# The second feed-forward matrix as seven half-size block products, in three of four blocks

## The diff under test

In the first three of a layer's four blocks, the eight tiles of the second matrix are taken as four pairs. The weight pair (1024 x 256) is cut into 2 x 2 by alternate 128-row tiles and the two 128-column halves, the hidden features into 2 x 2 by alternate tiles and the two 256-token halves, and each pair is computed by seven products of half the size in every direction (`product`) instead of eight, with sums and differences of weight quarters (`sums_raw`, `fourth_raw`, split into `EH`, `EL` and the fourth slot of `blocks_of`) and of token quarters (`token_raw`, split into `TH`, `TL`). Partial results that several outputs share are copied from bank to bank by ScalarE (`chain_copy`), and VectorE adds five pieces to the residual. One more product opens `u`, and two of a pair's products are 512 columns wide, so that they open a whole bank.

ScalarE takes the relu unscaled and squares it. The norm's factor is left out of the hidden features: the residual is multiplied by the mean square in the first block (`rescale` with `res_rstd`), and by `rstd` squared (`nt`) in the last block, which keeps the old form. The diff, cut to its core (the waits of `first_halves_hi`, `first_halves_lo`, `last_quarter_hi`, `last_quarter_lo` and `third_sum`, `fourth_sum` are left out: they split the two left quarters of a weight pair, the lower right one, and make one 512-column sum each; for pairs 1 to 3 of a block the lower right low part is GpSimd's):

```diff
+        TH, TL = sb("TH", [P, 4, 768], F32R, c=a3), sb("TL", [P, 4, 768], F32R, c=a3)
+        EH = sb("EH", [P, 2, 1536], F32R, c=a3)
+        sb("over_cs", [P, 1792], c=a3)
+        EL = sb("EL", [P, 2, 1536], F32R, c=a3)
...
+        def blocks_of(w, t):
+            return w[:, t % 4:t % 4 + 2, :].rearrange("p a (h n) -> p (a h) n", h=2)
+        def quarters(t):
+            return raw[:, t // 2 % 2, :].rearrange("p (k j i c) -> p j i k c", k=4, j=2, i=2)
+        def corners(t):
+            return raw[:, t // 2 % 2, :].rearrange("p (k y c) -> p y k c", k=4, y=4)[:, 0::3]
+        def four(ap):
+            return ap.rearrange("p (k c) -> p k c", k=4)
+        def strip(q):
+            first = plan["ff", 0][1] % 2
+            return U[:, first, 0:256], U[:, 1 - first, 0:256], Z[:, 1024 * (q % 2):1024 * (q % 2) + 1024], T[:, 0:256]
...
+                def sums_hi_of(q, b, i):
+                    t = t0 + 8 + 2 * q
+                    act.wait_ge(weight_sums, b * 12 + (w0 + 3 * q + i + 1))
+                    if i == 0:
+                        dst, src = EH[:, q % 2, 0:1024], sums_raw[:, q % 2, 0:1024]
+                    elif i == 1:
+                        dst, src = EH[:, q % 2, 1024:1536], sums_raw[:, q % 2, 1024:1536]
+                    else:
+                        dst, src = blocks_of(WH, t)[:, 3], fourth_raw[:]
+                    a.activation(dst, src, ACT.Copy).then_inc(sums_hi, 1)
+                def chain_copy(q, b, i):
+                    p1, u, z, _ = strip(q)
+                    act.wait_ge(chain_done, b * 8 + (c0 + 2 * q + i + 1))
+                    if i == 0:
+                        dst, src = u, p1
+                    else:
+                        dst = z.rearrange("p (a h n) -> p a h n", a=2, h=2)[:, :, 1]
+                        src = u.unsqueeze(1).broadcast_to([P, 2, 256])
+                    a.activation(dst, src, ACT.Copy).then_inc(chain_copied, 1)
...
+                w0, c0, u0, m0 = 12 * SEVENS * l, 8 * SEVENS * l, 8 * BLOCKS * l, count["mh"]
+                def ff_sevens(b, first=False):
+                    for i in range(8):
+                        kp = i // 2
+                        if i < 6:
+                            conv(t0 + i + 2, b)
+                        if i == 5:
+                            sums_hi_of(0, b, 0)
+                            sums_hi_of(0, b, 1)
+                        elif i == 6:
+                            first_halves_hi(t0 + 8, b, (psum_done, b * 16 + (r0 + 6)))
+                        elif i == 7:
+                            sums_hi_of(0, b, 2)
+                            last_quarter_hi(t0 + 8, b, r0 + 6)
+                        if first and i == 0:
+                            stat(plan["ff_stat", l])
+                        act.wait_ge(psum_done, b * 16 + (r0 + i + 1))
+                        act.wait_ge(result_taken, b * 16 + (r0 + i))
+                        if not first or i >= 2:
+                            act.wait_ge(relu_squared, b * 8 + (u0 + i - 1))
+                            act.wait_ge(second_hi_ready, b * 8 + (m0 + i - 1))
+                        a.activation(tb[:, i % 2, :], U[:, (r0 + i) % 2, :], ACT.Relu).then_inc(result_taken, 1)
+                        act.wait_ge(result_taken, b * 16 + (r0 + i + 1))
+                        a.activation(sq[:, i % 2, :], tb[:, i % 2, :], ACT.Square).then_inc(relu_squared, 1)
+                        if i % 2 == 0:
+                            act.wait_ge(token_sums, b * 12 + (w0 + 3 * kp + 1))
+                            a.activation(XH[:, i, :], sq[:, 0, :], ACT.Copy).then_inc(second_hi_ready, 1)
+                        else:
+                            a.activation(XH[:, i, :], tb[:, 1, :], ACT.Square).then_inc(second_hi_ready, 1)
+                            act.wait_ge(token_sums, b * 12 + (w0 + 3 * kp + 3))
+                            a.activation(TH[:, kp, :], token_raw[:, kp, :], ACT.Copy).then_inc(token_hi, 1)
+                    for q in range(4):
+                        t = t0 + 8 + 2 * q
+                        chain_copy(q, b, 0)
+                        if q < 3:
+                            sums_hi_of(q + 1, b, 0)
+                            sums_hi_of(q + 1, b, 1)
+                            first_halves_hi(t + 2, b, (psum_done, b * 16 + (r0 + 8 + 2 * q)))
+                            chain_copy(q, b, 1)
+                            sums_hi_of(q + 1, b, 2)
+                            last_quarter_hi(t + 2, b, r0 + 8 + 2 * q)
+                        else:
+                            conv(t + 2, b)
+                            chain_copy(q, b, 1)
+                            conv(t + 3, b)
+                ff_sevens(0, first=True)
+                with act.Fori(1, SEVENS) as b:
+                    ff_sevens(b)
                 ff_block(BLOCKS - 1, last=True)
+                count["mh"] += 8 * BLOCKS
...
+                if keep is not None:
+                    v.tensor_copy(keep, Z[:, c0:c1])
...
+                def rescale(kt, by, base):
+                    if base or kt:
+                        dve.wait_ge(rescaled, 16 * l + base + kt)
+                    v.tensor_tensor(xT[:, kt, :], xT[:, kt, :], by[:, 0:S], ALU.mult).then_inc(rescaled, 1)
+                w0, h0, k0 = 12 * SEVENS * l, 4 * SEVENS * l, 4 * SEVENS * l
+                def corner_sums(q, b):
+                    t = t0 + 8 + 2 * q
+                    dve.wait_ge(raw_landed[t // 2 % 2], b * 64 + 16 * (t // 4 + 1))
+                    if q >= 2:
+                        dve.wait_ge(psum_done, b * 16 + (r0 + 8 + 2 * q - 2))
+                    shared = quarters(t)[:, 0, 1].unsqueeze(1).broadcast_to([P, 2, 4, P])
+                    out_ = sums_raw[:, q % 2, 0:1024].rearrange("p (j k c) -> p j k c", j=2, k=4)
+                    v.tensor_tensor(out_, corners(t), shared, ALU.subtract).then_inc(weight_sums, 1)
...
+                def sums_lo_of(q, b, i):
+                    t = t0 + 8 + 2 * q
+                    if i == 0:
+                        dve.wait_ge(sums_hi, b * 12 + (w0 + 3 * q + 2))
+                        dve.wait_ge(weight_sums, b * 12 + (w0 + 3 * q + 3))
+                        hi, lo_, src = EH[:, q % 2, :], EL[:, q % 2, :], sums_raw[:, q % 2, :]
+                    else:
+                        dve.wait_ge(sums_hi, b * 12 + (w0 + 3 * q + 3))
+                        hi, lo_, src = blocks_of(WH, t)[:, 3], blocks_of(WL, t)[:, 3], fourth_raw[:]
+                    v.tensor_tensor(lo_, src, hi.bitcast(F32), ALU.subtract).then_inc(sums_lo, 1)
...
+                def token_tile(i, b):
+                    kp = i // 2
+                    c0, c1 = slice(0, 256), slice(256, 512)
+                    dve.wait_ge(relu_squared, b * 8 + (u0 + i + 1))
+                    if i % 2 == 0:
+                        v.tensor_tensor(sq[:, 0, c1], sq[:, 0, c0], sq[:, 0, c1], ALU.subtract).then_inc(token_sums, 1)
+                    else:
+                        v.tensor_tensor(token_raw[:, kp, c0], sq[:, 1, c1], sq[:, 0, c1], ALU.subtract).then_inc(token_sums, 1)
+                    dve.wait_ge(second_hi_ready, b * 8 + (m0 + i + 1))
+                    v.tensor_tensor(XL[:, i, :], sq[:, i % 2, :], XH[:, i, :].bitcast(F32), ALU.subtract).then_inc(second_ready, 1)
+                    if i % 2:
+                        dve.wait_ge(token_sums, b * 12 + (w0 + 3 * kp + 2))
+                        v.tensor_tensor(token_raw[:, kp, c1], sq[:, 1, c0], token_raw[:, kp, c0], ALU.subtract)
+                        v.scalar_tensor_tensor(out=token_raw[:, kp, 512:768], in0=token_raw[:, kp, c0], scalar=-1.0, in1=sq[:, 0, c0],
+                                               op0=ALU.mult, op1=ALU.subtract).then_inc(token_sums, 1)
+                def token_low(kp, b):
+                    dve.wait_ge(token_hi, b * 4 + (k0 + kp + 1))
+                    v.tensor_tensor(TL[:, kp, :], token_raw[:, kp, :], TH[:, kp, :].bitcast(F32), ALU.subtract).then_inc(token_lo, 1)
+                def add_first(q, b):
+                    dve.wait_ge(chain_copied, b * 8 + (2 * h0 + 2 * q + 1))
+                    p1, _, _, _ = strip(q)
+                    v.tensor_tensor(xT[:, 2 * q, 0:256], xT[:, 2 * q, 0:256], p1, ALU.add).then_inc(half_added, 1)
+                def add_right(q, b):
+                    _, _, _, e = strip(q)
+                    dve.wait_ge(fifth_done, b * 4 + (h0 + q + 1))
+                    right = xT[:, 2 * q:2 * q + 2, 256:512]
+                    v.tensor_tensor(right, right, e.unsqueeze(1).broadcast_to([P, 2, 256]), ALU.add).then_inc(half_added, 1)
+                def add_lower(q, b):
+                    dve.wait_ge(psum_done, b * 16 + (r0 + 8 + 2 * q + 2))
+                    _, _, z, _ = strip(q)
+                    v.tensor_tensor(xT[:, 2 * q + 1, 0:256], xT[:, 2 * q + 1, 0:256], z[:, 256:512], ALU.add).then_inc(half_added, 1)
+                def add_tops(q, b):
+                    _, _, z, _ = strip(q)
```

(269 more changed lines are left out.)

12 lines of the change are left out of this document (6 added, 6 removed).

## The computation

```
def rmsnorm_2(x, g):
    xf = x.astype(jnp.float32)
    y = xf * lax.rsqrt(jnp.mean(xf * xf, axis=-1, keepdims=True) + EPS) * g.astype(jnp.float32)
    return y.astype(x.dtype)
...
for l in range(DEPTH):
    ...
    h = rmsnorm_2(x, mlp_norm[l])
    u = jnp.square(jax.nn.relu(jnp.einsum('bsd,df->bsf', h, w_ff1[l])))
    x = x + jnp.einsum('bsf,fd->bsd', u, w_ff2[l])
```

## The kernel as it stood

| what | us |
|---|---|
| time, median of 3 runs (lowest to highest) | 1581.99 (1581.69 to 1582.69) |
| the profiled execution's own time | 1582.14 |
| its span in the profile | 1580.4 |
| TensorE busy | 1545.9 (98%) |
| VectorE busy | 898.6 (57%) |
| ScalarE busy | 699.1 (44%) |
| GpSimd busy | 158.2 (10%) |
| from 670 to 750 us, inside the first layer's feed-forward blocks: TensorE, VectorE, ScalarE busy | 80.00, 31.59, 21.72 of 80 |

### Its profile

How to read it: one execution, slowest core, us unless ns; L and a number is a source line. 1 busy time by engine, 2 the same in 40 slices (tenths; PEclk the granted TensorE clock), 3 DMA queues, 4 the chain that set the end, 5 groups by cost and what they waited for, 6 DMA issues and landing times.

```text
span 1580.4 us, 20932 instructions
## 1 busy us (share of the span) xinstructions
PE 1545.9 (98%) x7877; PEld 1263.2 (80%) x7877; DVE 898.6 (57%) x1494; ACT 699.1 (44%) x1189; POOL 158.2 (10%) x128
## 2 busy tenths in 40 slices
PE   9999999999999999999999999999999999999998
PEld 8766888877778788888888888778788888888886
DVE  6776558566765876534344355666785534344343
ACT  5556532545554864413223235563774423223232
POOL 4000222032000223000000011000223000000001
PEclk9999999999999999999999999999999999999999
DMA  6111223322212113332323323212112233323231
GB/s 187 62 54 40 94 81 107 107 94 80 80 54 81 54 54 94 107 107 81 107 83 103 106 80 107 81 54 74 61 54 81 89 98 107 95 91 106 80 106 53
DMA packets 127286, 135.62 MB, mean 86 GB/s; under 512 B 2458, under 2 KB 120804, under 8 KB 127204
## 3 DMA queue, kind: packets, MB, share of 16 engines
q1 hardware_dynamic: 126048, 133.18, 25.9%
q0 software_dynamic: 288, 1.05, 0.2%
q10 hardware_dynamic: 868, 0.31, 0.2%
HBM read 132.43 MB, written 2.10 MB: 85 GB/s over the span
## 4 chain that ended last, share of the span: by engine, by line
PE 82%; DVE 8%; ACT 4%; issue 4%; POOL 1%; DVEq 0%; ACTq 0%; POOLq 0%
PE U L1543 23%; PE U L1545 23%; PE U L1544 22%; PE U L1588 2%; PE U L1590 2%; PE U L1589 2%; DVE pr L998 1%; PE Z L1723 1%; PE Z L1738 1%; PE O L1790 1%; PE T L1763 1%; ACT tb L755 1%; PE O L1775 1%; DVE WL L947 1%; PE Z L1647 1%
## 5 line engine op out<-in xcount | busy, mean ns | idle before, releaser
L1543 PE MATMUL U<-XH,WL 128*128 128x512 f32 x976 | 386.7, 396 | 1.9 <-issue 1.9
L1545 PE MATMUL U<-XH,WH 128*128 128x512 f32 x976 | 380.9, 390 | 0.0
L1544 PE MATMUL U<-XL,WH 128*128 128x512 f32 x976 | 380.5, 390 | 0.0
L1543 PE MATMUL U<-MH,WL 128*128 128x512 f32 x848 | 336.8, 397 | 3.2 <-DVE tb L1404 1.7
L947 DVE TENSOR_TENSOR WL<-raw,WH 128x1024 fp32r<-128x1024 f32 x229 | 293.7, 1283 | 68.5 <-ACT WH L580 59.0
L580 ACT ACTIVATE WH<-raw 128x1024 fp32r<-128x1024 f32 x245 | 255.9, 1049 | 170.1 <-PE U L1545 167.7
L1545 PE MATMUL U<-MH,WH 128*128 128x512 f32 x848 | 330.6, 390 | 0.0
L1544 PE MATMUL U<-ML,WH 128*128 128x512 f32 x848 | 330.2, 389 | 0.0
L1543 PEld LDWEIGHTS U<-XH,WL 128*128 128x128 f32 x976 | 183.5, 188 | 44.7 <-issue 8.4
L1545 PEld LDWEIGHTS U<-XH,WH 128*128 128x128 f32 x976 | 183.5, 188 | 38.9
L1544 PEld LDWEIGHTS U<-XL,WH 128*128 128x128 f32 x976 | 183.7, 188 | 36.3 <-issue 0.2
(11 more groups left out here) (222 smaller groups left out, 1670.6 us busy)
## 6 DMA issues: line engine op xcount, KB each, us to landing
raw<-in_w_ff SPq DMA_DIRECT2D x64, 1024.0 KB, 5.3
raw<-in_w_in SPq DMA_DIRECT2D x24, 1024.0 KB, 5.1
raw<-in_attn_w_in SPq DMA_DIRECT2D x9, 1024.0 KB, 5.1
raw<-in_pool_w_in SPq DMA_DIRECT2D x8, 1024.0 KB, 5.3
raw<-in_w_o SPq DMA_DIRECT2D x8, 1024.0 KB, 5.1
raw<-in_attn_w_out SPq DMA_DIRECT2D x4, 1024.0 KB, 5.0
raw<-in_pool_w_out SPq DMA_DIRECT2D x4, 1024.0 KB, 5.0
xin<-in_x SPq DMA_DIRECT2D x2, 1024.0 KB, 6.4
```

Source lines behind the costliest of these rows:

```text
L1543: mm(o, wl, xh, start=first, stop=False, **kw)
L1544: mm(o, wh, xl, start=False, stop=False, **kw)
L1545: return mm(o, wh, xh, start=False, stop=last, **kw)
```

## Forecast, written ahead of the run

The prediction took TensorE to bound the feed-forward stages: 1582 us, less 11.3 saved over twenty-four pairs, plus 6 of first-pair waits in six blocks, gave 1577 us, range 1568 to 1590.

## Timing with the edit

About level: a run takes 0.23% more time than it did.

The changed kernel takes 1585.36 us (median of 16 runs, 1584.76 to 1586.29) against 1581.55 us for the kernel before beside it: a ratio of 1.0023, 95% interval 1.0016 to 1.0029. It is 3.81 us slower; 5 us faster was forecast.

What follows compares the result with a forecast made beforehand.

Steps and rivals of the forecast that it cites:

- A launch of 256 columns costs 0.120 us: TensorE, output pairs: 83 x 0.120 + 2 x 0.227 = 10.41 us instead of 10.88; twenty-four pairs save 11.3 us.
- the 12.5%: TensorE, output pairs: 12.5% fewer columns, said to give only 0.47 us a pair.
- VectorE's backlog: First pair of a block: VectorE's adds end at about 11.3 us instead of 10.41; 1.0 us waiting with restart, 6 us in all.
- the releaser that the forecast named: Second pair of a block: TensorE may start it only after the last of VectorE's first-pair adds, at about 11.3 us.
- All six blocks cost the same: First pair's wait on TensorE: some 0.9 us, 1.0 with the restart, counted alike in six blocks, 6 us.
- of the rescaling only the last block's needs a look: Last block: its rescaling fits under its 5.4 us tiles; no cost added.
- The strongest way to slower: Every pair: chained ScalarE-VectorE waits stretch it past 10.88 us, about 0.3 us beyond break-even, 1589 us; slower by over 0.2%: 0.22.
- The sum: Whole kernel: 1582 - 11.3 + 6 = 1577 us.

## Looking back

### Why the forecast went wrong, and which part of it held

The changed kernel is 3.81 us slower (1585.36 against 1581.55 us). The main cause is the eight multiplications of the residual by the mean square, 0.69 us each, which the change puts on VectorE in tiles 1 to 3 of the first block of each of the two layers. With them left out the kernel took 1576.52 us: they cost 8.84 us in all, and without them the change is a gain of 5 us.

- *A launch of 256 columns costs 0.120 us, so a pair of output tiles takes 10.41 us in place of 10.88.* Held: 0.120 us a launch, and 10.42 us for each of pairs two to four. That gives 0.46 us a pair, 24 x 0.46 = 11.0 us. The gain is small for two reasons. The columns fall by 9.4% and not by the 12.5% that the forecast named beside its sum: with the opener and the two wide products a pair has 83 x 256 + 2 x 512 = 22272 columns against 48 x 512 = 24576. And half the columns take more than half the time (0.120 against 0.227 us). By the Trainium skill, page "TensorE: Matmul & The Clock Gate", section "Back-to-back issue gap", the gap of an isolated product at full clock is about N / 2.4 + 2.5 ns; an estimate from it is 109 ns for 256 columns and 216 for 512. The traces, at a granted clock of 1.00, show 120 and 227, 5 to 10% more. For a sustained stream the same section gives about 131 ns for 512 columns; the 227 ns measured here do not agree with that, and the measurement decides.
- *In the first pair of each block TensorE waits about 1 us for VectorE's backlog, 6 us in six blocks.* Held in size: in the second block the first pair took 11.40 us, 0.98 more than the others, 5.9 us in six. The trace puts the wait down to a copy by ScalarE instead (0.63 us). With that copy made earlier the time was 1585.45 us, unchanged, and the wait stood before the last of VectorE's adds that the second pair needs. So the releaser that the forecast named stood behind the listed one: with the listed wait gone, VectorE's add still held the second pair back to the same time.
- *All six blocks cost the same, and of the rescaling only the last block's needs a look.* The last block held: it took 87.06 us against 87.04 before. The step that failed is the first block: the forecast put its eight multiplications at nothing, without a price. That block starts with a delay, since the norm's statistics come first: VectorE took up the first tile 6.15 us after TensorE's last launch for it, against 1.95 in the second block. From there on ScalarE and VectorE go round in a ring, once for each tile: ScalarE waits for the token sums that VectorE makes, VectorE for the weight tile that ScalarE converts, and behind both ScalarE takes the relu that frees TensorE's bank. The two engines catch up as long as a round is shorter than the 5.44 us in which TensorE makes a tile: it took 4.05 us in the kernel before, and 4.90 with the multiplications left out. With three multiplications in it the round took 6.80 us and the next two 6.20 and 6.08, so the delay grew. When the round came in which both engines also prepare the first pair's weights (7.85 us; 7.34 with the multiplications left out), TensorE stood still for want of a free bank. The first block's first matrix took 41.24 us in place of 38.53, and its four pairs, for which VectorE came late, 44.29 in place of 42.65: 4.35 us a layer, 8.7 in two.
- *The strongest way to slower: waits between ScalarE and VectorE stretch every pair of a block past 10.88 us, to 1589 us.* It did not happen: pairs two to four took 10.42 us. Waits between these two engines did cost the time, but in the first matrix of the first blocks, where the forecast did not look. That 1585.36 us lies within its range of 1568 to 1590 us is therefore luck.
- *The sum.* 11.0 us of gain, 5.9 and 8.7 us of waits: 3.6 us slower, against 3.81 measured. The forecast's 1577 us is the time of the kernel without the eight multiplications.

Was VectorE too full? Not in the first matrix. With the same multiplications moved to where VectorE idled 1.92 us for ScalarE, behind the token sums that ScalarE needs, the first matrix was back at 38.53 us with VectorE busy 31.21 of it, and the kernel took 1579.30 us. That place gave back 6.06 of the 8.84 us. Of the other 2.8 us, the first block's pairs hold (43.76 - 42.60) x 2 = 2.3, since VectorE still comes late to the last token tile; whether another place would give this back too was not tested. The last 0.5 us is not traced to a cause; in the profiles this kernel's first block was 0.67 us later already where the norm's statistics end (627.46 against 626.79 us), behind work that was not changed.

### What to carry to other kernels

Price added work separately for the stage with the least slack, here the first block after a norm, and do not multiply an inner block by the count. Where two engines hand work back and forth, count the length of a round and not the busy share: an operation ahead of what the other engine waits for can cost nearly its full length (2.1 us of multiplications took a round from 4.90 to 6.80 us), and the same one behind it may cost nothing. Before a wait is removed, look for the next one that would hold the engine just as long.

### What was not expected of the hardware

GpSimd's multiplications of 128 x 512 float32 slowed VectorE by more than they took off it. For the 13.21 us that eight of them took, rows of VectorE with two operands grew from 0.42 to 1.50 us, and from 0.69 to 1.00 and 1.78 us. In the first block's first matrix VectorE was busy 32.85 us without the eight rows, against 30.83 with them, and the kernel took 1589.31 us, 4 us more than with the work on VectorE. The Trainium skill, page "GPSIMD Engine Reference", section "Key points", names such a contention, for VectorE instructions "with two SBUF inputs"; the trace agrees, with a factor of 1.4 to 3.6.
